# Value cache read in place, cache copies in long runs and in another order, squares moved to VectorE, in a one-core decoder step

## The chip, the cores and the metric

The kernel runs on one core of a Trainium2 chip. The metric is the time of one execution on the device in microseconds (us); three runs of the kernel before gave 1444.41 to 1447.12 us with a median of 1446.03 us. The profiled execution took 1444.41 us, and its span, from the first to the last recorded instruction, was 1442.4 us: 2.0 us of its time lie around the span.

A core has a matrix engine (PE, with its weight loads shown apart as PEld), a vector engine (DVE), an activation engine (ACT), a general engine (POOL) and a sync engine (SP) which here does nothing but issue transfers. Transfers issued by SP go to queue q1, by ACT to q10, by POOL to q0. All three are worked off by the same 16 DMA engines.

## The reference

One layer of a decoder for 256 prompt tokens and 8 sample tokens, all in 32-bit floats:

```python
z = rmsnorm(x) @ w_in                 # split into lru x, lru gate, q, k, v, two merge gates
# branch A: conv of width 4, RG-LRU scan, gelu gate, projection
# branch B: q and k RMS-normed per head, rotary on 32 of 128 dims, attention in 3 groups of 4 heads
#           (window, dilation) = (128,1), (512,4), (2048,16)
x += (sigmoid(g_lru) * b_lru + sigmoid(g_att) * b_att) @ w_out
x += moe(rmsnorm(x))                  # softmax router, top 4 of 32 experts, clamped SwiGLU
x += sigmoid(rmsnorm(x) @ w_ple_gate) * (ple @ w_ple)
```

The 8 sample tokens attend to caches of 128, 512 and 1024 past positions (every position, every 4th, every 16th). Each cache is also an output: the window moved on by one position with the new key and value at its end:

```python
k_all = concat([cache[:, :, 0], k]); v_all = concat([cache[:, :, 1], v])
news.append(stack([k_all[:, -wb:], v_all[:, -wb:]], axis=2))      # kv_g*_sample
```

So apart from the arithmetic the step copies some 54 MB from one place in DRAM to another.

## The kernel before, in words

Everything is written out by hand, engine by engine; the order of the instructions of each engine is the order of the code, and engines meet at semaphores.

SP loads the big operands of PE, 2 MB at a time, into a ring of six slots of 16 KB per partition. The projection `w_in` comes in 17 pieces of 4 output tiles each through slots 0 to 2; piece `p` is issued when piece `p - 3` is used up. PE makes 68 tiles of z (`z_tile`, line 533). Tiles 0 to 11 are q, 12 to 23 are k, 24 to 31 the lru input, 32 to 43 v, and from 44 on the gates. ACT copies each tile out of PSUM (`evac`, line 983), and for the 24 tiles of q and k it also writes the squares into `sq_qk` (line 977), which lies in slots 4 and 5.

After tile 13 and again after tile 25 PE sums these squares with a matmul of ones (`qk_sums`, line 561), ACT takes the roots in place (`qk_roots`, line 998), and DVE takes the reciprocal, scales, fetches the rotated halves by two transfers of POOL (lines 1536 and 1537) and applies the rotation (`normed`, lines 1238 to 1245). Behind `normed(0)` DVE spreads the sample queries (line 1251), for which `stream_scores(0)` on PE waits.

Slot 3, called `stream`, carries one after another the three key caches (`kt0` to `kt2`), the weights of the recurrence (`wrg`) and the three value caches (`vt0` to `vt2`). The host lays keys and values out so that each of the 128 partitions has one run of 16 KB (8 KB for the third). PE uses the values in `stream_values` (lines 580 and 583), which stands in its program behind attention steps 1, 2 and 3. The attention of the prompt has 8 steps; each step has scores (line 624), three z tiles, transposes (line 636) and the weighing of values (line 646).

ACT also issues the cache copies, 24 calls of `shift` (line 368: cache `g` of sample `b` without its first row, in rows of 4 KB: the row number modulo 16 is the outer dimension) and three calls of `shift_rest` (line 374: what is left of each cache at the end, 15 rows of each sample). The calls are strewn between its evacuations: `both(b)` copies caches 0 and 1 of sample `b`, `shift(act, 2, b)` the 4 MB of cache 2.

After the attention come the output projections (lines 716 and 739), the router, and 32 experts in a loop. Each expert takes six transfers of 2 MB (`load`, line 479) into the six slots; a slot is refilled as soon as PE has used it. Behind the experts SP loads `w_ple_gate` (line 398), PE makes the last eight tiles (line 951), DVE and ACT finish them, and SP stores the result in three parts (line 505). At the end SP waits until all copies have landed.

Of the kernel before, what the change touches and what calls it, by code (L numbers as in the profile page):

```python
# [14 lines left out]
P = 128  # L15
D = 1024
KT = D // P
NP, NS = 256, 8
T = NP + NS
# [3 lines left out]
NG = 3  # L23
NHEAD = NG * HPG
WB = (128, 512, 1024)
DIL = (1, 4, 16)
# [5 lines left out]
CH = 512  # L32
NPIECE = 17
RING = (5, 3, 2, 0, 1, 4)
SPREAD_AT = (2, 0, 2, 0)
# [17 lines left out]
ALU = mybir.AluOpType  # L53
# [178 lines left out]
def build(nc, a):  # L232

    with ExitStack() as ctx:
# [127 lines left out]
        def z_bank(n):  # L362
            return n % 4 if n < STEP else n % 2

        def shift(eng, g, b):

            n = (WB[g] - 1) // 16 * 16
            eng.dma_start(a[f"kvs{g}"][b, 0:n, :].rearrange("(r q) n -> q r n", q=16),
                          a[f"cache{g}"][b, 1:n + 1, :].rearrange("(r q) n -> q r n", q=16)).then_inc(S.kv_copy, 16)

# [10 lines left out]
        def _(sp):  # L381
# [9 lines left out]
            def piece(p):  # L391
# [3 lines left out]
                win(p, p % 3).then_inc(wins[p % 3], 16)  # L395

            def half(w, k0, view, sem):
                sp.dma_start(view.rearrange("p k n -> p (k n)"), w[k0 // 4]).then_inc(sem, 16)
# [22 lines left out]
            sp.wait_ge(S.gate_mm, 16)  # L421
            sp.dma_start(stream, a["vt0"]).then_inc(S.v0_in, 16)
            sp.dma_start(brt[:, :], a["b_router"]).then_inc(S.wr_in, 16)
            piece(14)
            sp.wait_ge(S.spv_mm, 1)
            sp.dma_start(stream, a["vt1"]).then_inc(S.v1_in, 16)
            piece(15)
            sp.wait_ge(S.spv_mm, 2)
            sp.dma_start(stream[:, 0:2048], a["vt2"]).then_inc(S.v2_in, 16)
            piece(16)  # L430
# [70 lines left out]
            half(a["w_ple_gate"], 0, wpg[0], S.wpg_in)  # L501
            half(a["w_ple_gate"], 4, wpg[1], S.wpg_in)
            for k0, k1 in ((0, 3), (3, 6), (6, 8)):
                sp.wait_ge(S.y_ok, k1)
                sp.dma_start(a["yT"][:, k0:k1, :], sgp[:, k0:k1, :]).then_inc(S.out_done, 16)
# [7 lines left out]
        def _(pe):  # L513
# [39 lines left out]
            def qk_sums(m):  # L553

                pe.wait_ge(S.sq_qk, 12 * (m + 1))
                for c in range(7):
                    i = 7 * m + c
                    n = min(CH, 12 * T - c * CH)
                    if i >= 3:
                        pe.wait_ge(S.qkn_ev, i - 2)  # L560
                    mm(PS[:, 4 + i % 3, 0:n], ones, sq_qk[m][:, c * CH:c * CH + n], start=True, stop=True).then_inc(S.qkn_mm, 1)
# [10 lines left out]
            def stream_values(g):  # L572

                pe.wait_ge((S.v0_in, S.v1_in, S.v2_in)[g], 16)
                for i in range(8 if g < 2 else 4):
# [381 lines left out]
        def _(act):  # L957
# [17 lines left out]

            def square(n, src):
                A(sq_qk[n // 12][:, n % 12 * T:(n % 12 + 1) * T], src, ACT.Square).then_inc(S.sq_qk, 1)
# [53 lines left out]
            act.wait_ge(S.z_evac, 4)  # L1031
            for n in range(4):
                square(n, Z[:, n, :])
            evacs(4, 8)
# [5 lines left out]
            evacs(14, 16)  # L1040
            shift(act, 2, 0)
            evacs(16, 20)
            both(3)
            evacs(20, 24)
            shift(act, 2, 1)
            evacs(24, 26)
            qk_roots(1)
            evacs(26, 28)
            both(4)
            evacs(28, 32)  # L1050
            shift(act, 2, 2)
            evacs(32, 36)
            both(5)
            evacs(36, 40)
            rows_out(0)
            shift(act, 2, 3)
            evacs(40, 44)
# [6 lines left out]
            for n in range(16):  # L1064
# [4 lines left out]
                A(dst, PS[:, 4 + n % 3, 0:T], ACT.Sigmoid, bias=feat[:, j, c:c + 1]).then_inc(S.gate_ev, 1)  # L1069
            both(6)  # L1070
            rows_out(1)
# [4 lines left out]
            for it in range(8):  # L1076
# [118 lines left out]
        def _(v):  # L1195
# [405 lines left out]
def layout(i):  # L1601
# [33 lines left out]
    for g in range(NG):  # L1635
        c = i[f"cache_kv_g{g}"][0]
        out[f"cache{g}"] = c.reshape(NS, WB[g], 2 * CH)
        v = c[:, ::DIL[g], 1].reshape(NS, SKEYS[g], CH)
        v = v.transpose(1, 0, 2) if g < 2 else v.reshape(NS // 2, 2, SKEYS[g], CH).transpose(1, 2, 0, 3)
        out[f"vt{g}"] = np.ascontiguousarray(v).reshape(P, -1)  # L1640
        out[f"kt{g}"] = np.ascontiguousarray(c[:, ::DIL[g], 0].transpose(3, 0, 2, 1)).reshape(P, -1)
# [50 lines left out]
```

## Time and profile before

| | |
|---|---|
| median of 3 runs | 1446.03 us |
| profiled execution | 1444.41 us, span 1442.4 us |
| PE busy | 1339.7 us (93%) |
| DVE busy | 375.8 us (26%) |
| ACT busy | 222.2 us (15%) |
| DMA | 530.38 MB, 368 GB/s over the span |
| queue of SP (q1) | 470.67 MB, 78.6% of the 16 engines' span |
| queue of ACT (q10) | 54.43 MB, 10.6% |
| queue of POOL (q0) | 4.76 MB, 1.0% |

A share of a queue is the time that its packets took, summed over all engines, as a part of 16 engines' span. A packet in these records is one run of contiguous bytes for the queues of SP and ACT. The mean granted clock of PE over the span is 0.988 of full speed.

### The profile page before, as it was taken

How to read it: one execution, taken by the hardware profiler on the slowest of the kernel's cores; microseconds unless marked ns; L12 is line 12 of the kernel's file. 1: busy time of each engine (PE TensorE's matmuls, PEld its weight loads, DVE VectorE, ACT ScalarE, POOL GpSimd, SP SyncE). 2: the span in 40 equal slices, each digit the busy share in tenths (PEclk: the TensorE clock that was granted, in tenths of full speed). 3: DMA queues.
4: the chain of work that ended last, by engine and by line, in shares of the span. 5: the costliest groups of instructions: out<-in, count | busy, mean ns of one | idle time of the engine just before them, and what ended most of it. 6: DMA issues, size and time to landing. Idle time of an engine off the chain costs nothing.

```text
span 1442.4 us, 15957 instructions
## 1 busy us (share of the span) xinstructions
PE 1339.7 (93%) x6663; PEld 680.7 (47%) x6663; DVE 375.8 (26%) x523; ACT 222.2 (15%) x395; POOL 17.2 (1%) x33
## 2 busy tenths in 40 slices
PE   6999999769998999999999999999999999999978
PEld 5787878658875333333333333333333233333327
DVE  3069715111223221221221212222122121211224
ACT  1212145224003011011010110101101011011011
POOL 0000111000000000000000000000000000000000
PEclk9999999889999999999999999999999999999999
DMA  9779999995713899999999999999999999999960
GB/s 383 289 252 396 335 383 345 295 391 195 288 63 149 345 429 426 429 427 427 429 429 428 427 429 428 429 427 429 428 428 428 428 429 429 428 428 429 427 294 31
DMA packets 50121, 530.38 MB, mean 368 GB/s; under 512 B 6029, under 2 KB 6173, under 8 KB 21221
## 3 DMA queue, kind: packets, MB, share of 16 engines
q1 hardware_dynamic: 34944, 470.67, 78.6%
q10 hardware_dynamic: 13717, 54.43, 10.6%
q0 software_dynamic: 1424, 4.76, 1.0%
q8 instruction: 27, 0.44, 0.1%
q14 instruction: 9, 0.07, 0.0%
HBM read 525.08 MB, written 58.38 MB: 404 GB/s over the span
## 4 chain that ended last, share of the span: by engine, by line
DMA 47%; PE 45%; DVE 3%; ACT 2%; ACTq 1%; issue 1%; SPq 0%; POOL 0%; DVEq 0%
DMA ring<-in_wexp 45%; PE PS L799 17%; PE PS L533 12%; PE PS L716 3%; PE PS L951 2%; PE PS L739 2%; DMA ring<-in_vt 1%; DVE ring L1238 1%; ACTq L374 1%; PE PS L546 1%; PE PS L814 1%; PE PS L845 1%; PE PS L611 1%; DMA ring<-in_win 1%; PE PS L771 1%
## 5 line engine op out<-in xcount | busy, mean ns | idle before, releaser
L799 PE MATMUL PS<-ring,Zb 128*64 128x512 f32 x3072 | 687.3, 597 | 42.7 <-DMA ring<-in_wexp 39.5
L799 PEld LDWEIGHTS PS<-ring,Zb 128*64 128x64 f32 x3072 | 210.6, 137 | 470.1 <-issue 371.2
L533 PE MATMUL PS<-hT,ring 128*128 128x264 f32 x1024 | 233.1, 387 | 0.0
L533 PEld LDWEIGHTS PS<-hT,ring 128*128 128x128 f32 x1024 | 193.8, 191 | 32.8 <-issue 0.4
L1475 DVE COPY Zb<-PS 64x512 f32<-64x512 f32 x32 | 21.9, 683 | 317.7 <-PE PS L799 317.7
L1154 ACT ACTIVATE Zb<-Zb 128x512 f32<-128x512 f32 x32 | 20.1, 629 | 449.9 <-DVE Zb L1453 449.9
L1146 ACT ACTIVATE Zb<-PS 128x512 f32<-128x512 f32 x32 | 19.1, 597 | 362.6 <-PE PS L828 362.6
L1443 DVE TENSOR_TENSOR xc<-xc,PS 128x528 f32<-128x528 f32 x68 | 47.6, 700 | 104.5 <-PE PS L845 95.6
L845 PE MATMUL PS<-Zb 128*128 128x264 f32 x240 | 69.5, 412 | 0.0
L845 PEld LDWEIGHTS PS<-Zb 128*128 128x128 f32 x240 | 40.6, 189 | 52.6 <-issue 48.7
L1464 DVE TENSOR_SCALAR Zb<-PS 128x512 f32<-128x512 f32 x32 | 22.1, 691 | 155.0 <-PE PS L799 155.0
L814 PE MATMUL PS<-Zb 128*64 128x512 f32 x256 | 61.2, 599 | 0.5 <-ACT Zb L1136 0.5
L1453 DVE TENSOR_SCALAR Zb<-PS 128x512 f32<-128x512 f32 x32 | 22.1, 691 | 150.0 <-PE PS L799 150.0
L1238 DVE RECIPROCAL ring<-ring 128x3168 f32<-128x3168 f32 x2 | 39.9, 19952 | 39.6 <-ACT ring L998 39.6
L805 PE MATMUL PS<-cst,Zb 128*128 128x128 f32 x256 | 42.0, 287 | 7.8 <-ACT Zb L1146 6.2
L983 ACT ACTIVATE Zb<-PS 128x264 f32<-128x264 f32 x64 | 24.9, 388 | 156.3 <-PE PS L533 137.5
L805 PEld LDWEIGHTS PS<-cst,Zb 128*128 128x128 f32 x256 | 26.8, 140 | 42.1 <-issue 25.2
L824 PE MATMUL PS<-Zb,cst 1*64 1x512 f32 x256 | 34.8, 613 | 0.0
L828 PE MATMUL PS<-Zb 8*64 8x512 f32 x128 | 34.4, 613 | 0.0
L951 PE MATMUL PS<-hT,ring 128*128 128x264 f32 x128 | 30.6, 403 | 3.3 <-issue 3.3
L814 PEld LDWEIGHTS PS<-Zb 128*64 128x64 f32 x256 | 16.9, 136 | 33.2 <-issue 32.3
L739 PE MATMUL PS<-hT,ring 128*128 128x264 f32 x128 | 29.5, 386 | 0.0
(228 smaller groups left out, 797.9 us busy)
## 6 DMA issues: line engine op xcount, KB each, us to landing
ring<-in_wexp SPq DMA_DIRECT2D x192, 2048.0 KB, 24.4
ring<-in_win SPq DMA_DIRECT2D x17, 2048.0 KB, 11.7
out_kvs<-in_cache ACTq DMA_DIRECT2D x8, 4032.0 KB, 38.7
out_kvs<-in_cache ACTq DMA_DIRECT2D x8, 1984.0 KB, 20.4
ring<-in_kt SPq DMA_DIRECT2D x2, 2048.0 KB, 14.1
ring<-in_vt SPq DMA_DIRECT2D x2, 2048.0 KB, 15.6
ring<-in_w_br_lru SPq DMA_DIRECT2D x2, 2048.0 KB, 13.9
ring<-in_w_out SPq DMA_DIRECT2D x2, 2048.0 KB, 10.3
```

The costliest lines, as they stand in the source:

```text
L533: last = mm(PS[:, z_bank(n), 0:T], w[:, k, t * P:(t + 1) * P], hT[:, k, :], start=(k == 0), stop=(k == KT - 1))
L716: last = mm(PS[:, bank + m % 4, 0:T], weights(k)[:, m * P:(m + 1) * P], src[:, k, :], start=(k == 0), stop=(k == nk - 1))
L739: last = mm(PS[:, 4 + m % 4, 0:T], wout[k // 4][:, k % 4, m * P:(m + 1) * P], hT[:, k, :], start=(k == 0), stop=(k == KT - 1))
L799: last = mm(PS[CAP * h:CAP * (h + 1), bank, :], src[:, k, f:f + CAP], w[:, k, h * CH:(h + 1) * CH], start=(not seeded and slot % 2 == 0 an ...
L805: last = nc.tensor.transpose(PS[:, bank, j * P:(j + 1) * P], src[:, j * P:(j + 1) * P], ident)
L814: mm(PS[CAP * h:CAP * (h + 1), 5, :], pick[:, b, o * CAP:(o + 1) * CAP], hrow[:, b, h * CH:(h + 1) * CH], start=(b == 0), stop=False)
L824: last = mm(PS[CAP * h:CAP * (h + 1), bank, :], ones[at:at + 1, 0:CAP], brow[at:at + 1, h * CH:(h + 1) * CH], start=True, stop=False)
L828: last = mm(PS[CAP * h:CAP * (h + 1), 5, :], pick[0:NS, 2, o * CAP:(o + 1) * CAP], hrow[0:NS, 2, h * CH:(h + 1) * CH], start=False, stop=True)
L845: last = mm(PS[:, 2 + t, 0:T], yb[:, c:c + P], gpickT[:, :], start=True, stop=True)
L951: last = mm(PS[:, PG_AT[m], 0:T], wpg[k // 4][:, k % 4, m * P:(m + 1) * P], hT[:, k, :], start=(k == 0), stop=(k == KT - 1))
L1238: link(nc.vector.reciprocal(sq_qk[m], sq_qk[m]))
L1443: TT(x, x, PS[:, at:at + 2, 0:T], ALU.add).then_inc(S.added, 1)
```

## The change

Four things are changed together.

1. The copies: `shift` takes the rows of a cache as 16 contiguous stretches instead of 16 interleaved ones. As built, cache 2 of a sample goes in 64 runs of 16128 floats (64.5 KB) instead of 1008 runs of 4 KB, cache 1 in 32 runs of 62 KB, cache 0 in 16 runs of 28 KB.
2. The host no longer lays out the values. SP reads them from the caches themselves; each run is now the 2 KB of values of one position. The third load is split into two, one per half of the partitions.
3. The order of the copies: `both` is called earlier, `shift(act, 2, b)` later. Samples 6 and 7 of cache 2 and the three `shift_rest` are issued by SP, behind the loads of `w_ple_gate` and when PE has finished the first of its last eight tiles.
4. The squares: ACT no longer writes them. DVE squares all 12 tiles of q (and of k) with one instruction at the head of `normed`, and `qk_sums` waits for that.

```diff
+EARLY = 6
 def shift(eng, g, b):
-    eng.dma_start(a[f"kvs{g}"][b, 0:n, :].rearrange("(r q) n -> q r n", q=16),
+    eng.dma_start(a[f"kvs{g}"][b, 0:n, :].rearrange("(q r) n -> q (r n)", q=16),
...
+def cached_v(g):
+    return a[f"cache{g}"].rearrange("b (k r) n -> k b r n", r=DIL[g])[:, :, 0, CH:2 * CH]
-sp.dma_start(stream, a["vt0"]).then_inc(S.v0_in, 16)
+sp.dma_start(vts, cached_v(0)).then_inc(S.v0_in, 16)
...
-sp.dma_start(stream[:, 0:2048], a["vt2"]).then_inc(S.v2_in, 16)
+for odd in range(2):
+    sp.dma_start(vts2[64 * odd:64 * odd + 64, :, :], cached_v(2)[:, odd::2, :]).then_inc(S.v2_in, 16)
 half(a["w_ple_gate"], 4, wpg[1], S.wpg_in)
+sp.wait_ge(S.pg_mm, 1)
+for g in range(NG):
+    shift_rest(sp, g)
+for b in range(EARLY, NS):
+    shift(sp, 2, b)
 def qk_sums(m):
-    pe.wait_ge(S.sq_qk, 12 * (m + 1))
+    pe.wait_ge(S.sq_qk, m + 1)
 def evac(n):
-    if n < 24:
-        square(n, PS[:, z_bank(n), 0:T])
 for it in range(8):
...
-                if it == 1:
-                    both(7)
-                if it < 4:
-                    shift(act, 2, it + 4)
-                if it == 4:
-                    for g in range(NG):
-                        shift_rest(act, g)
+                if it in (1, 2, 4):
+                    shift(act, 2, it + 2 if it < 3 else 5)
 def normed(m):
+    v.wait_ge(S.z_evac, 12 * (m + 1))
+    TT(sq_qk[m], zz, zz, ALU.mult).then_inc(S.sq_qk, 1)
     v.wait_ge(S.qkn_ev, 7 * (m + 1))
```

On DVE, around the normalisation of q and k, the kernel before has (`ring` is where the squares lie, `Zb` holds z):

```order
L1238 RECIPROCAL ring<-ring 128x3168
L1239 SCALAR_TENSOR_TENSOR Zb<-Zb,gqk,ring 128x3168
L1243 TENSOR_TENSOR ring<-ring,Zb 32x3168
L1244 TENSOR_TENSOR Zb<-Zb 32x3168
L1245 TENSOR_TENSOR Zb<-Zb,ring 32x3168
L1251 COPY Zb<-Zb 128x4x8 x3
L1238 RECIPROCAL ring<-ring 128x3168
```

and the changed one, in its own line numbers:

```order
L1237 TENSOR_TENSOR ring<-Zb 128x3168
L1240 RECIPROCAL ring<-ring 128x3168
L1241 SCALAR_TENSOR_TENSOR Zb<-Zb,gqk,ring 128x3168
L1245 TENSOR_TENSOR ring<-ring,Zb 32x3168
L1246 TENSOR_TENSOR Zb<-Zb 32x3168
L1247 TENSOR_TENSOR Zb<-Zb,ring 32x3168
L1253 COPY Zb<-Zb 128x4x8 x3
L1237 TENSOR_TENSOR ring<-Zb 128x3168
L1240 RECIPROCAL ring<-ring 128x3168
```

The squares of k (the second L1237) stand behind the whole rotation of q and the three copies of the sample queries.

On ACT, from the weighing of attention step 1 to that of step 2 and the copy behind it, the kernel before has (L1027 is the evacuation of a weighing, L983 that of a z tile, L1015 the exponentials, L1023 the transposed weights):

```order
L1027 ACTIVATE attT<-PS 128x128
L368 DMA out_kvs<-in_cache 16x7x1024
L368 DMA out_kvs<-in_cache 16x31x1024
L368 DMA out_kvs<-in_cache 16x63x1024
L983 ACTIVATE Zb<-PS 128x264
L1015 ACT_TABLE_LOAD
L1015 ACTIVATE ring,sm<-ring,sm 128x384
L983 ACTIVATE Zb<-PS 128x264
L1023 ACTIVATE ring<-PS 128x384
L983 ACTIVATE Zb<-PS 128x264
L1027 ACTIVATE attT<-PS 128x128
L368 DMA out_kvs<-in_cache 16x63x1024
```

and the changed one:

```order
L1034 ACTIVATE attT<-PS 128x128
L369 DMA out_kvs<-in_cache 64x16128
L990 ACTIVATE Zb<-PS 128x264
L1022 ACT_TABLE_LOAD
L1022 ACTIVATE ring,sm<-ring,sm 128x384
L990 ACTIVATE Zb<-PS 128x264
L1030 ACTIVATE ring<-PS 128x384
L990 ACTIVATE Zb<-PS 128x264
L1034 ACTIVATE attT<-PS 128x128
L369 DMA out_kvs<-in_cache 64x16128
```

The 4 MB copies behind steps 1 and 2 stay where they were, as 64 runs instead of 16 times 63; the two smaller ones have left.

## Rows read from the trace of the kernel before

**Rows 1.** The page: the chain that ended last, by engine and by line.
```profile
DMA 47%; PE 45%; DVE 3%; ACT 2%; ACTq 1%; issue 1%; SPq 0%; POOL 0%; DVEq 0%
DMA ring<-in_wexp 45%; PE PS L799 17%; PE PS L533 12%; PE PS L716 3%; PE PS L951 2%; PE PS L739 2%; DMA ring<-in_vt 1%; DVE ring L1238 1%; ACTq L374 1%; PE PS L546 1%; PE PS L814 1%; PE PS L845 1%; PE PS L611 1%; DMA ring<-in_win 1%; PE PS L771 1%
```

**Rows 2.** The chain in order of time: start us, us, what.
```profile
247.77 21.12 DMA ring<-in_vt
...
1120.95 25.86 DMA ring<-in_wexp
```

**Rows 3.** Timeline, 108 to 153 us: start us, us, engine line op, [idle before <-releaser].
```profile
108.36 0.39 ACT L983 ACTIVATE Zb<-PS 128x264 f32<-128x264 f32 x1
...
110.15 3.45 DVE L1243 TENSOR_TENSOR ring<-ring,Zb 32x3168 f32<-32x3168 f32 x1 [13.39 <-DMA ring<-Zb]
...
114.99 5.51 PE L561 MATMUL PS<-ring,cst 128*128 128x512 f32 x14
...
120.59 0.39 DVE L1251 COPY Zb<-Zb 128x32 f32<-128x32 f32 x3
...
141.28 3.52 DVE L1239 SCALAR_TENSOR_TENSOR Zb<-Zb,gqk,ring 128x3168 f32<-128x3168 f32 x1
...
152.59 3.45 DVE L1243 TENSOR_TENSOR ring<-ring,Zb 32x3168 f32<-32x3168 f32 x1 [7.79 <-DMA ring<-Zb]
```

**Rows 4.** Timeline: scores at the head of steps 2, 4, 6; first projection; ACT's stall.
```profile
247.64 0.94 PE L624 MATMUL PS<-Zb 128*128 128x128 f32 x6
...
288.51 0.94 PE L624 MATMUL PS<-Zb 128*128 128x128 f32 x6
...
301.17 18.98 ACTq L374 DMA_DIRECT2D out_kvs<-in_cache  x3
...
329.62 0.83 PE L624 MATMUL PS<-Zb 128*128 128x128 f32 x6
...
356.28 28.65 PE L716 MATMUL PS<-Zb,ring 128*128 128x264 f32 x128
```

**Rows 5.** Timeline, 245 to 270 us.
```profile
245.78 1.93 PE L580 MATMUL PS<-ring 128*8 128x128 f32 x64
...
245.89 2.45 ACTq L368 DMA_DIRECT2D out_kvs<-in_cache  x3
...
247.77 0.33 SPq L426 DMA_DIRECT2D ring<-in_vt  x1
...
251.35 0.88 POOL L1562 DMA_DIRECT2D out_hp<-lt  x1 [30.89 <-DVE lt L1328]
...
260.30 0.58 ACTq L368 DMA_DIRECT2D out_kvs<-in_cache  x1
268.94 3.60 PE L580 MATMUL PS<-ring 128*8 128x128 f32 x64 [8.68 <-DMA ring<-in_vt]
```

**Rows 6.** DMA views of 112-114, 233-235, 94-96, 258-264, 900-1200 us: packets, MB, share.
```profile
q1 hardware_dynamic: 39, 0.64, 78.1%
q10 hardware_dynamic: 39, 0.16, 20.4%
...
DMA packets 180, 0.74 MB, mean 369 GB/s; under 512 B 0, under 2 KB 0, under 8 KB 180
...
DMA packets 139, 0.57 MB, mean 285 GB/s; under 512 B 0, under 2 KB 0, under 8 KB 139
...
DMA packets 64, 0.26 MB, mean 44 GB/s; under 512 B 18, under 2 KB 18, under 8 KB 53
...
DMA packets 8856, 128.47 MB, mean 428 GB/s; under 512 B 1000, under 2 KB 1000, under 8 KB 1020
```

**Rows 7.** DMA issues of the whole span: tile, engine, count, KB each, us to landing.
```profile
xc<-in_xT POOLq DMA_DIRECT2D x1, 1056.0 KB, 25.4
```

**Rows 8.** Timeline, 1407 us to the end.
```profile
1407.02 9.04 PE L951 MATMUL PS<-hT,ring 128*128 128x264 f32 x32 [3.30 <-issue]
...
1424.94 15.38 SPq L505 DMA_DIRECT2D out_yT<-Zb  x3
```

More of the change, by code:

```diff
@@ L367, in shift @@
             n = (WB[g] - 1) // 16 * 16
-            eng.dma_start(a[f"kvs{g}"][b, 0:n, :].rearrange("(r q) n -> q r n", q=16),
-                          a[f"cache{g}"][b, 1:n + 1, :].rearrange("(r q) n -> q r n", q=16)).then_inc(S.kv_copy, 16)
+            eng.dma_start(a[f"kvs{g}"][b, 0:n, :].rearrange("(q r) n -> q (r n)", q=16),
+                          a[f"cache{g}"][b, 1:n + 1, :].rearrange("(q r) n -> q (r n)", q=16)).then_inc(S.kv_copy, 16)
         def shift_rest(eng, g):
@@ L425, in _ @@
             sp.wait_ge(S.spv_mm, 1)
-            sp.dma_start(stream, a["vt1"]).then_inc(S.v1_in, 16)
+            sp.dma_start(vts, cached_v(1)).then_inc(S.v1_in, 16)
             piece(15)
             sp.wait_ge(S.spv_mm, 2)
-            sp.dma_start(stream[:, 0:2048], a["vt2"]).then_inc(S.v2_in, 16)
+            for odd in range(2):
+                sp.dma_start(vts2[64 * odd:64 * odd + 64, :, :], cached_v(2)[:, odd::2, :]).then_inc(S.v2_in, 16)
             piece(16)
@@ L572, in stream_values @@
             def stream_values(g):
-                pe.wait_ge((S.v0_in, S.v1_in, S.v2_in)[g], 16)
+                pe.wait_ge((S.v0_in, S.v1_in, S.v2_in)[g], 32 if g == 2 else 16)
                 for i in range(8 if g < 2 else 4):
@@ L974, in _ @@
             A(nsp[:, 1, :], nsp[:, 0, :], ACT.Ln, bias=ones[:, 0:1]).then_inc(S.nsp, 1)
-            def square(n, src):
-                A(sq_qk[n // 12][:, n % 12 * T:(n % 12 + 1) * T], src, ACT.Square).then_inc(S.sq_qk, 1)
             def evac(n):
                 act.wait_ge(S.z_done, n + 1)
-                if n < 24:
-                    square(n, PS[:, z_bank(n), 0:T])
                 A(Z[:, n, :], PS[:, z_bank(n), 0:T], ACT.Copy).then_inc(S.z_evac, 1)
@@ L1031, in _ @@
             act.wait_ge(S.z_evac, 4)
-            for n in range(4):
-                square(n, Z[:, n, :])
             evacs(4, 8)
@@ L1040, in _ @@
             evacs(14, 16)
-            shift(act, 2, 0)
+            both(3)
             evacs(16, 20)
-            both(3)
+            both(4)
             evacs(20, 24)
-            shift(act, 2, 1)
+            both(5)
             evacs(24, 26)
@@ L1048, in _ @@
             evacs(26, 28)
-            both(4)
+            both(6)
             evacs(28, 32)
-            shift(act, 2, 2)
+            both(7)
             evacs(32, 36)
-            both(5)
+            shift(act, 2, 0)
             evacs(36, 40)
             rows_out(0)
-            shift(act, 2, 3)
+            shift(act, 2, 1)
             evacs(40, 44)
@@ L1069, in _ @@
                 A(dst, PS[:, 4 + n % 3, 0:T], ACT.Sigmoid, bias=feat[:, j, c:c + 1]).then_inc(S.gate_ev, 1)
-            both(6)
+            shift(act, 2, 2)
             rows_out(1)
@@ L1637, in layout @@
         out[f"cache{g}"] = c.reshape(NS, WB[g], 2 * CH)
-        v = c[:, ::DIL[g], 1].reshape(NS, SKEYS[g], CH)
-        v = v.transpose(1, 0, 2) if g < 2 else v.reshape(NS // 2, 2, SKEYS[g], CH).transpose(1, 2, 0, 3)
-        out[f"vt{g}"] = np.ascontiguousarray(v).reshape(P, -1)
         out[f"kt{g}"] = np.ascontiguousarray(c[:, ::DIL[g], 0].transpose(3, 0, 2, 1)).reshape(P, -1)
```

## The prediction, made before the result was known

> **What bounds the kernel now.** I read the chain of waits first, then the same chain in order of time, then the timeline wherever the chain leaves PE, then the DMA views there. The chain is 45% PE and 47% DMA, and nearly all of the DMA is expert weights [rows 1]. In the expert loop each expert costs one such wait of 25.86 us and a few us of PE [rows 2], and the engines move 428 GB/s [rows 6]: that part is bound by bytes, which the change leaves alone. No copy is in flight there, before or after. The loop starts when the work in front of it is done, so whatever the change gains or loses in the first 356 us moves everything behind it, rigidly. In front PE is busy nearly always, and three places count: the sums of squares, where PE now waits for ACT and shall wait for DVE; the wait of 21.12 us on the chain for the second value load [rows 2]; and ACT's stall in issuing the last copies [rows 4]. The fourth place is the end.
>
> **The squares.** Removed are 24 squares of about 0.3 us on ACT, which wait for PE anyway: nothing. Added are two products of 128x3168 on DVE. The nearest row is the one of the same size, 3.52 us [rows 3]. For q it runs while PE still has tiles 12 and 13 to make (two tiles take twice as long as the square): hidden. For k it isn't. Tile 23 is out at 108.75 us (108.36 + 0.39) and PE is ready for the sums at 114.99, but DVE is in the rotation of q: it waits 13.39 us for the rotated halves, starts at 110.15 and ends its third copy at 120.98 [rows 3]. From the landing to that end are 10.83 us. The landing should come sooner, since smaller copies are queued in that stretch (`both(4)`, `both(5)` instead of `both(3)` and a 4 MB one); the second rotation shows a wait of 7.79 us, which would put the landing at 104.55 [rows 3]. I take 107. Then the copies end at 117.8, the square at 121.4 with its signals, and the sums start 6.5 to 7 us late; the ends are 4 and 10 us. PE is also slow right after a long wait. The 8.68 us for values are followed by 3.60 us for a group that took 1.93 us just before [rows 5]; over the step that is some 2.5 us (below). I add 2, and the reciprocal behind the sums moves along. **Squares: +9, between +4 and +13.** Behind the waiting sums stand all further z tiles, so nothing hides it.
>
> **ACT's stall.** Issuing three `shift_rest` took 18.98 us of ACT's time, while PE needed its exponentials [rows 4]. Two steps take 26.66 us without disturbance (356.28 - 329.62) and took 41.11 us with it (329.62 - 288.51); 0.3 us of that is an extra transpose. The change issues them on SP at the end, and the copies left to ACT are 64 runs each instead of 1008, so I expect no stall in their place. **-14.2**, between -14.2 and -10 if some issue time stays.
>
> **The second value load.** Steps 2 and 3 took 40.87 us (288.51 - 247.64), of which 3.0 us are the values' own matmuls: 11.2 us are lost, 8.68 of them waiting until 268.94 and the other 2.5 in PE's slow start behind it [rows 4, 5]. What happens there: SP issues the load at 247.77. At 251.35 POOL begins to store the last state, 4 bytes at a time. From 258 to 264 us the 16 engines move only 44 GB/s [rows 6], and the load, whose bytes had nearly all gone before, gets its last ones after that.
>
> How the queues share matters now. From 112 to 114 us both had work: 39 packets of 16 KB from SP and 39 of 4 KB from ACT, 78.1% of the time against 20.4% [rows 6]. So the engines take packets in turn, whatever their size. After the change ACT's packets are of 64.5 KB. At 26.8 GB/s per engine (428 / 16, [rows 6]) one takes 2.4 us, and a 4 MB copy has four per engine, 9.6 us. The value load has 64 packets of 2 KB per engine, where it had 8 of 16 KB. A 4 KB packet takes at most 178 ns (16 engines times 2 us by 180 packets), so 85 ns for 2 KB is my estimate: 5.4 us in all. Bytes per turn turn round: a copy used to take a fifth of the time, and now hardly lets the values through. On the old clock: the copy issued at 245.89 has the engines until about 257, and some 4 to 12 of the 64 packets pass. Then the small stores take about 8 us (258 to 266). At 260.30 ACT issues the next copy [rows 5]; PE doesn't hold it up, since it stands behind the weighing of step 2, before the values are waited for. It takes 9.6 us in the midst. The residual load of 1056 KB [rows 7] takes 2.5 us, the values' remaining packets 5. 258 + 8 + 9.6 + 2.5 + 5 is 283, a wait of 22.7 us instead of 8.7. **+14.** The lower end is -11.2, when no wait is left; the upper +20, when the small stores take as long as the gap from 251 to 269 allows. The third load (32 packets per engine) has three z tiles to cover it and its copy is through by then; the first is issued a whole step before it is needed; both are hidden.
>
> The Trainium skill, "DMA: Bandwidth & Descriptors", section "Queues, rings and completion order", has an engine drain a packet of typically 9 to 17 descriptors before it changes the queue. By that a turn of SP would carry nine or more of the 2 KB runs, and the load would pass within four to seven turns. The 39 against 39 speak against it, as the rows count single runs of 4 and 16 KB. The same page, section "Latency and other measured facts", measures 164 GB/s for row pitches of 2 MiB; the eight runs of a partition lie 2 MiB apart here. By that the load would take 13 us instead of 5 and the sum would be 1463; no row shows such a pitch.
>
> **The end.** PE finishes the first of its last tiles at about 1411.5 (half of 1407.02 to 1416.06), and the last store is issued at 1440.3 [rows 8]. In between SP now puts 1.47 MB of rests and 8.26 MB of copies in front of the stores. At 428 GB/s they take 22.7 us and are through by 1437, hidden. At 369 GB/s, what copies alone reached in 233 to 235 us [rows 6], they take 26.4, end at 1440, and the stores of 0.8 MB behind them cost up to 2 us. **+1**, between 0 and +7 (285 GB/s, the slowest stretch of copies alone [rows 6]: 34 us).
>
> **The sum.** The profiled execution took 1444.4 us, span 1442.4 and 2.0 around it. 1444.4 + 9 - 14.2 + 14 + 1 = 1454.2. It was 1.6 us below the median of the runs, so for a median I add 1.6 and say 1455.5. Alone it can lie between 1449 and 1463.
>
> **The rivals.**
> - *The values come through as now.* If a run of 64.5 KB doesn't keep the engine to itself (the rows show only 4 against 16 KB), copies and values share by bytes, the small stores stay what holds the load up, and +14 becomes about 0. For it: the load's bytes had passed before the stall, and what ended the wait was the stores, not the copies. Against it: equal counts in every stretch with both queues. Time 1455.5 - 14 = 1441.5, faster or the same. It decides as soon as the second value load lands before 269 us plus the 9 of the squares.
> - *The values pass before the small stores* (a turn carries many short runs). The whole loss of 11.2 goes: 1455.5 - 25 = 1430.5. Only the counts of 39 speak against it.
> - *The copies stick out at the end.* They must be done in 27 us, 363 GB/s, and copies alone have shown 369 and 285 [rows 6]. At 285 the end moves by 7 instead of 1: 1461.5.
> - *The strided reads are slow*: they run at the 285 GB/s that is the slowest row of an undisturbed queue, or worse, so 7.4 us or more for 2.1 MB instead of 5.4, on top of everything in front: 1457.5 and up. No row shows a read with gaps.
>
> **How the numbers follow.** The forecast 0.49, values as now 0.29, values early 0.06, the end sticks out 0.10, slow strided reads 0.06. Within 0.2% (2.9 us around 1446.0) is about what a measurement of this kernel can tell from no change. Faster: two thirds of the second case, all of the third, 0.01 of the rest: 0.27. The same: the rest of the second, 0.05 of the forecast: 0.14. Slower: 0.59. The range from 1436 to 1464 leaves out the third case and the tails of the others, somewhat under 2 in 10.
>
> **What would show it.** In the profile of the changed kernel: the sums of squares of k start at 121 us behind a wait for DVE, not at 115. No long issue of ACT at step 4; steps 4 and 5 take 27 us. The wait of PE in front of the second value load is over 20 us and ends after the copy issued at step 2 has landed; in 2 us with both queues at work the counts are equal and ACT's share is far the larger. The last copies land before 1440 plus the shift. The prediction is wrong if the second value load waits under 12 us, and its mechanism is wrong if that wait is long though no copy is in flight.

## The result

| | before | changed |
|---|---|---|
| median on one chip (runs) | 1445.22 us (4) | 1481.53 us (4) |
| lowest to highest | 1444.11 to 1447.12 | 1479.91 to 1485.53 |
| ratio, 95% interval | | 1.0254, 1.023 to 1.0277 |
| span of the profiled execution | 1442.4 us | 1478.6 us |

The change makes the kernel 36 us slower. The direction was forecast, the size was not: 1455.5 us, with a range that ended at 1464.

The page after, beside [rows 1]: queues, the chain, the largest wait of PE outside the experts, the value load among the DMA issues.

```profile
q1 hardware_dynamic: 37701, 480.40, 79.0%
q10 hardware_dynamic: 1120, 44.70, 8.7%
...
DMA 49%; PE 42%; DVE 6%; ACT 2%; issue 1%; SPq 0%; POOL 0%; DVEq 0%; ACTq 0%
DMA ring<-in_wexp 44%; PE PS L811 16%; PE PS L545 9%; DMA ring<-in_cache 3%; PE PS L728 3%; DVE ring L1240 3%; PE PS L963 2%; PE PS L751 2%; DMA ring<-Zb 2%; PE PS L558 1%; PE PS L826 1%; PE PS L573 1%; PE PS L857 1%; PE PS L623 1%; DMA ring<-in_win 1%
...
L592 PE MATMUL PS<-ring 128*8 128x128 f32 x128 | 5.5, 346 | 34.7 <-DMA ring<-in_cache 34.7
...
ring<-in_cache SPq DMA_DIRECT2D x2, 2048.0 KB, 35.0
```

The reader is to see two new links: the value load (`ring<-in_cache`, 3%) and DVE with its rotation (`ring<-Zb` 2%, L1240 up from 1% to 3%). ACTq has gone from 1% to 0%.

The timeline of the changed kernel (start us, us, engine, line, operation, [idle before <-what ended it]; in its numbers the sums are L573, the sample keys' scores L580, the values L592, a step's scores L636, the sample's own product of query and key L678, the last tiles L963; on the side of the transfers L369 issues a copy, L375 the rests, L431 the second values, L517 the result):

```profile
125.12 7.31 PE L573 MATMUL PS<-ring,cst 128*128 128x512 f32 x14 [9.65 <-DVE ring L1237]
...
159.42 1.08 PE L580 MATMUL PS<-ring,Zb 128*8 128x64 f32 x64 [1.50 <-DMA ring<-in_kt]
...
178.99 0.32 PE L678 MATMUL PS<-cst,prod 128*8 128x1 f32 x24 [4.06 <-DVE prod L1257]
...
263.15 0.52 ACTq L369 DMA_DIRECT2D out_kvs<-in_cache  x1
264.90 0.94 PE L636 MATMUL PS<-Zb 128*128 128x128 f32 x6
265.03 0.38 SPq L431 DMA_DIRECT2D ring<-in_cache  x1
268.61 0.88 POOL L1564 DMA_DIRECT2D out_hp<-lt  x1 [30.89 <-DVE lt L1330]
277.56 0.52 ACTq L369 DMA_DIRECT2D out_kvs<-in_cache  x1
312.19 3.60 PE L592 MATMUL PS<-ring 128*8 128x128 f32 x64 [34.67 <-DMA ring<-in_cache]
331.15 0.94 PE L636 MATMUL PS<-Zb 128*128 128x128 f32 x6
357.69 0.83 PE L636 MATMUL PS<-Zb 128*128 128x128 f32 x6
...
1435.31 9.05 PE L963 MATMUL PS<-hT,ring 128*128 128x264 f32 x32 [3.25 <-issue]
1440.83 2.92 SPq L375 DMA_DIRECT2D out_kvs<-in_cache  x3
1443.81 1.24 SPq L369 DMA_DIRECT2D out_kvs<-in_cache  x2
1453.23 15.38 SPq L517 DMA_DIRECT2D out_yT<-Zb  x3
```

Against [rows 4] and [rows 8] this gives the balance:

| stretch | before | changed | difference | forecast |
|---|---|---|---|---|
| start to the scores of step 2 | 247.64 | 264.90 | +17.3 | +9 |
| step 2 to step 4 | 40.87 | 66.25 | +25.4 | +14 |
| steps 4 and 5 | 41.11 | 26.54 | -14.6 | -14.2 |
| step 6 to the last tiles | 1077.40 | 1077.62 | +0.2 | 0 |
| last tiles to the end | 35.4 | 43.3 | +7.9 | +1 |

The sum is 36.2 us, the difference of the spans. Three terms were forecast too small, none had the wrong sign, and the loop of the experts moved rigidly.

### The profile page after: what moved, and what is told of

Same layout as the page of the kernel before. It is cut to its first block, busy times and chain, and to the rows that moved or that the text cites. A ratio compares the mean times of both kernels' runs of the same rounds, so it can differ in the third digit from the quotient of the medians.

```text
span 1478.6 us, 15938 instructions
## 1 busy us (share of the span) xinstructions
PE 1341.4 (91%) x6663; PEld 680.5 (46%) x6663; DVE 382.6 (26%) x525; ACT 215.3 (15%) x371; POOL 17.2 (1%) x33
## 4 chain that ended last, share of the span: by engine, by line
DMA 49%; PE 42%; DVE 6%; ACT 2%; issue 1%; SPq 0%; POOL 0%; DVEq 0%; ACTq 0%
DMA ring<-in_wexp 44%; PE PS L811 16%; PE PS L545 9%; DMA ring<-in_cache 3%; PE PS L728 3%; DVE ring L1240 3%; PE PS L963 2%; PE PS L751 2%; DMA ring<-Zb 2%; PE PS L558 1%; PE PS L826 1%; PE PS L573 1%; PE PS L857 1%; PE PS L623 1%; DMA ring<-in_win 1%
## 5 line engine op out<-in xcount | busy, mean ns | idle before, releaser
L545 PE MATMUL PS<-hT,ring 128*128 128x264 f32 x1024 | 233.9, 388 | 0.0
L1240 DVE RECIPROCAL ring<-ring 128x3168 f32<-128x3168 f32 x2 | 39.9, 19954 | 17.6 <-ACT ring L1005 17.6
L592 PE MATMUL PS<-ring 128*8 128x128 f32 x128 | 5.5, 346 | 34.7 <-DMA ring<-in_cache 34.7
L963 PE MATMUL PS<-hT,ring 128*128 128x264 f32 x128 | 30.6, 402 | 3.2 <-issue 3.2
```

Source lines behind the costliest of these rows:

```text
L545: last = mm(PS[:, z_bank(n), 0:T], w[:, k, t * P:(t + 1) * P], hT[:, k, :], start=(k == 0), stop=(k == KT - 1))
L963: last = mm(PS[:, PG_AT[m], 0:T], wpg[k // 4][:, k % 4, m * P:(m + 1) * P], hT[:, k, :], start=(k == 0), stop=(k == KT - 1))
L1240: link(nc.vector.reciprocal(sq_qk[m], sq_qk[m]))
```

## The experiments

Each was timed against the kernel before on its own chip, where that took 1448.18, 1449.22, 1447.27 and 1449.33 us (four chips); the ratio is to that, with its 95% interval behind it. To compare variants of different chips I use the ratios and the traces; one trace is one execution, and can lie some us off the median.

### The squares

**a_sq_act**: the changed kernel with the squares back on ACT.

```diff
+if n < 24: square(n, PS[:, z_bank(n), 0:T])           # ACT, in evac
...
-TT(sq_qk[m], zz, zz, ALU.mult).then_inc(S.sq_qk, 1)   # DVE, in normed
```

> The changed kernel with the squares of q and k back on ACT. Theory: the whole shift of 17.3 us that the changed kernel has at the head of its attention steps (scores of step 2 at 264.90 instead of 247.64) comes from the squares, by the wait of 9.65 us for DVE and what follows it (slow PE, the key load and the products that come late). Expected: scores of step 2 at 248 to 250 us, time about 17 us shorter, 1464. Rival: half of the 17.3 us comes from the copies in long runs (the rotated halves and the third key load land late because of them): then the scores of step 2 stand at 254 to 258 and the time is 8 to 11 us shorter.

Measured: 1469.47 us (ratio 1.0151, 1.0118 to 1.0183), by the ratios some 15 us better than the changed kernel. The sums start at 115.12 again, the scores of step 2 at 249.19, 15.7 us sooner. The wait for values stays, 36.19 us. So all but 1.6 of the 17.3 us in the head go with the squares; the rival, that half of them stays whoever squares, is out.

**b_sq_dve**: the kernel before with the squares on DVE, the reverse edit.

> The kernel before with the squares of q and k on DVE, nothing else. Theory: the sums of k wait 9 to 10 us for DVE, whose square stands behind the rotation of q; with PE slow behind the wait and the reciprocal of k starting later, everything from there is 14 to 17 us late, and as nothing takes it up the time is 13 to 17 us longer, 1458 to 1463. Rival: steps 2 and 3, which wait for a load, take part of it up, since the loads are issued ahead: then the time is only 5 to 9 us longer.

Measured: 1462.44 us (1.0088, 1.0062 to 1.0115), 13 us by itself. The chain in order of time (start us, us, what), with nothing else of the change in the kernel:

```profile
97.60 12.74 DMA ring<-Zb
...
110.43 3.46 DVE ring L1238
...
121.26 3.37 DVE ring L1230
...
124.67 5.33 PE PS L561 x8
```

The square (L1230) stands behind the landing of the rotated halves, three products and the spread of the queries. In this trace, which at 1469.05 us is 6.6 above the median, the scores of step 2 come at 267.71, 20 us later than in [rows 4]: PE also waits 8.42 us for the product of queries and keys (L666), which comes after the second rotation. ACT's stall (19.34 us) and the wait for values (9.78 us) are those of before.

**a_sq_first**: the changed kernel with DVE's square of k between the scaling of q and its rotation.

```diff
-    TT(sq_qk[m], zz, zz, ALU.mult).then_inc(S.sq_qk, 1)
+    if m == 0:
...
+        TT(sq_qk[0], zz, zz, ALU.mult).then_inc(S.sq_qk, 1)
...
     v.wait_ge(S.qk_normed, m + 1)
+    if m == 0:
...
+        v.wait_ge(S.z_evac, 24)
+        TT(sq_qk[1], kk, kk, ALU.mult).then_inc(S.sq_qk, 1)
     v.wait_ge(S.rot_in, 32 * (m + 1))
```

> The changed kernel with DVE's square of k moved ahead of the rotation of q, so that it doesn't stand behind the landing of the rotated halves; the square of q stays where it is. Theory (what costs is the place behind the landing, not the engine): the square runs at 108.8 to 112.4 us, the sums of k start at 115 to 116 without a wait, the scores of step 2 start some 10 to 17 us sooner, as with the squares on ACT; 1468 to 1473. Rival (DVE's load itself delays the head: the rotation of q comes 1.5 us later and the queries spread wait behind it, the loads of keys wait next): less than half is got back, 1475 or above.

The timeline of DVE and PE:

```profile
108.96 3.46 DVE L1247 TENSOR_TENSOR ring<-Zb 128x3168 f32<-128x3168 f32 x1 [11.86 <-ACT Zb L990]
...
123.20 1.93 PE L580 MATMUL PS<-ring,Zb 128*8 128x128 f32 x64 [2.31 <-DVE Zb L1258]
...
304.08 3.60 PE L592 MATMUL PS<-ring 128*8 128x128 f32 x64 [38.79 <-DMA ring<-in_cache]
```

The sums start at 115.38 without a wait, the scores of step 2 at 252.68, 12.2 us sooner: most of what the squares cost was their place in DVE's order, and this half of the theory holds. The other 5.0 us of the 17.3 stay, among them waits of 2.31 us for the sample queries and 2.55 for the third keys. The time is another matter: median 1482.5 us (1.0241, 1.0207 to 1.0275), no better than the changed kernel and above the 1468 to 1473 that were expected. In the profiled run, its fastest (1474.04 us), the wait for values is 38.79 instead of 34.67 us and gives back a third of the gain. What took the rest in its slower runs (up to 1486.27) no trace here shows; it stays open.

### ACT's stall

**b_rest_sp**: the kernel before with only the three rests moved to SP at the end.

```diff
+sp.wait_ge(S.pg_mm, 1)
+for g in range(NG): shift_rest(sp, g)
...
-if it == 4:
-    for g in range(NG): shift_rest(act, g)
```

> The kernel before with one edit: the three shift_rest are issued by SP behind the load of w_ple_gate, when PE has finished the first of its last eight tiles. Theory: ACT's stall of 18.98 us goes, steps 4 and 5 take 27 us instead of 41.1, and 1.5 MB at the end are hidden: time 13 to 15 us shorter, 1431 to 1433. Rival: the stall is one of ACT's queue being full of 4 KB runs, and the next copy or evacuation inherits it: steps 4 and 5 stay over 35 us, time within 6 us of before.

Measured: 1433.12 us (0.9865, 0.9827 to 0.9904). The stall is gone: steps 4 and 5 take 26.53 us instead of 41.11. The wait for values stays (9.16 us). By the medians this one part of the change is worth 16 us.

### How the queues share

**b_runs64k**: the kernel before with copies in long runs. **b_values2k**: the kernel before with values read in 2 KB runs.

```diff
-    ....rearrange("(r q) n -> q r n", q=16)        # b_runs64k
+    ....rearrange("(q r) n -> q (r n)", q=16)
...
-sp.dma_start(stream, a["vt1"])                     # b_values2k
+sp.dma_start(vts, cached_v(1))
```

> The kernel before with the copies in runs of 28 to 64.5 KB, nothing else; the values in runs of 16 KB. Theory: two effects against each other. ACT's stall at the rests goes, since its queue holds 64 runs per copy instead of 1008: 13 us less. The second value load needs eight turns beside packets of 2.4 us and stands in longer small stores: PE waits 25 to 33 us instead of 8.7, 16 to 24 more. Sum 3 to 12 us longer. Rival 1: long runs are only a gain (fewer descriptors): 10 us or more shorter. Rival 2: the stall stays, for it is the outer dimension of 15 that costs the time: then 16 to 24 us longer.

> The kernel before with the values read in place in runs of 2 KB, nothing else; the copies keep their runs of 4 KB and their order. Theory (turns): the second load needs 64 turns per engine, each beside a 4 KB packet, 0.25 us: 16 us of turns and 10 or more in the small stores; PE waits 22 to 27 us instead of 8.7, time 12 to 18 us longer. Rival (the number of runs doesn't matter, only bytes and the small stores): the wait stays at 8 to 12 us and the time within 3 us.

Measured: long runs 1466.91 us (1.0101, 1.007 to 1.0132), short values 1453.32 us (1.0014, 0.9993 to 1.0036). In the first the wait is 33.24 us, and its head is late too: the scores of step 2 come at 256.88, 9.2 us later than in [rows 4], with waits of 3.06 us for the sample queries and 4.28 for the third keys in front of them. The timeline of the second:

```profile
291.73 3.60 PE L585 MATMUL PS<-ring 128*8 128x128 f32 x64 [29.71 <-DMA ring<-in_cache]
...
325.20 3.51 ACTq L374 DMA_DIRECT2D out_kvs<-in_cache  x3
```

Either edit alone makes the wait about 30 us, where [rows 5] has 8.68. The 12 to 18 us expected of the second didn't come: with 21 us more of waiting its median is only 4 us longer than that of its chip. In the trace steps 2 and 3 take 63.14 us, 22.3 more, but steps 4 and 5 take 26.53, 14.6 less, as the stall in ACT's issue fell from 18.98 us [rows 4] to 3.51 (3.27 in the first). My reading is that the copies drain while PE waits, and ACT finds room in its queue. In the changed kernel this exchange isn't to be had, since its rests are issued at the end.

**a_runs4k** and **a_values16k** are the reverse: the changed kernel with copies in 4 KB runs, and with values in the host's layout of 16 KB.

> The changed kernel with the copies in runs of 4 KB again, all else as changed. Theory (queues take packets in turn, so 64.5 KB against 2 KB starves the values): the values get a third of the engines instead of a thirtieth, the second value load takes 16 us of turns and some 10 us in the small stores, PE waits 14 to 18 us instead of 34.7, and the time falls by 17 to 21 us to about 1462; at the end the copies stick out a little further. Rival 1 (the gapped reads of 2 KB are slow by themselves): the wait stays over 30 us. Rival 2 (the small stores took longer in the changed kernel for reasons of their own): the wait stays over 28 us and the stretch in which the engines move under 100 GB/s stays 17 us long.

> The changed kernel with the three value loads in the host's layout again (one run of 16 KB per partition), copies still in runs of 64.5 KB. Theory: eight turns instead of 64, so the load needs eight turns: four of them stand beside the first copy, the rest fall into the small stores; PE waits 8 to 14 us instead of 34.7, time 1455 to 1462. Rival 1 (gapped reads slow by themselves): the same gain, 20 to 27 us; this run doesn't tell it from the theory, the run with short copies does. Rival 2 (small stores): the wait stays over 28 us.

Measured: 1469.16 us (1.0133, 1.0109 to 1.0158) with a wait of 26.38 us, and 1479.0 us (1.0207, 1.0181 to 1.0232) with one of 32.98. Both waits were expected far shorter (14 to 18 and 8 to 14 us), so neither half alone is the cause. Why 4 KB runs bring so little, the trace tells: from 270 to 284 us the engines of a_runs4k move 107 GB/s on average, and only 347 of the load's 1024 packets have passed by 284. The others take turns with the next copy. DMA queues of a_runs4k from 291 to 294 us (packets, MB, share of the 16 engines), then of the changed kernel from 270 to 272, and behind them two rows of a_runs4k's timeline:

```profile
q10 hardware_dynamic: 196, 0.79, 67.8%
q1 hardware_dynamic: 197, 0.40, 34.4%
...
q10 hardware_dynamic: 16, 1.03, 149.4%
q1 hardware_dynamic: 16, 0.03, 5.0%
...
106.31 3.45 DVE L1245 TENSOR_TENSOR ring<-ring,Zb 32x3168 f32<-32x3168 f32 x1 [9.61 <-DMA ring<-Zb]
...
299.64 3.60 PE L592 MATMUL PS<-ring 128*8 128x128 f32 x64 [26.38 <-DMA ring<-in_cache]
```

A packet's whole time counts in the window in which it starts, so a share can pass 100%.

196 packets of 4 KB against 197 of 2 KB: turn by turn, as [rows 6] with 39 and 39. By the Trainium skill, "DMA: Bandwidth & Descriptors", section "Queues, rings and completion order", an engine drains a packet of some 9 to 17 descriptors per turn; bundles of equal size in both queues would give equal counts as well. But beside the 64.5 KB runs 16 packets of 2 KB pass in a turn, one per engine, where bundles would bring nine or more per engine: against these runs the rows speak for turns of one.

The row at 106.31 belongs to the head. With the copies in the order of the change but in runs of 4 KB the rotated halves are used 4.6 us sooner than with long runs (110.88), the sums start at 120.54, and the scores of step 2 at 260.64 instead of 264.90. Some 4 us of the head's 17.3 are thus the long runs, which delay the halves behind which the square stands.

### The small stores and the copy in flight

Where do the 47.1 us of the value load, from issue to landing, go? DMA queues of the changed kernel from 265 to 276, 276 to 290 and 290 to 304 us, two rows each, and from 304 to 312.2 us, one row:

```profile
q10 hardware_dynamic: 52, 3.35, 130.9%
q1 hardware_dynamic: 32, 0.07, 1.8%
...
q1 hardware_dynamic: 78, 0.16, 40.9%
...
q10 hardware_dynamic: 18, 0.19, 16.0%
...
q10 hardware_dynamic: 65, 3.94, 74.8%
...
q1 hardware_dynamic: 90, 0.18, 5.5%
...
q1 hardware_dynamic: 893, 2.56, 83.5%
```

The load has 1024 packets, on SP's queue q1. While the copy issued at 263.15 runs (q10), 32 pass. Then for 14 us hardly anything moves, and 78 pass. Then the copy issued at 277.56 takes 14 us with its 64 packets, and 90 of SP pass. Only after that do 893 get through, in 8.2 us. The 14 nearly dead us, 46 GB/s on average, begin when the small pieces of POOL's stores, issued from 268.61 on, are at work: from 276 to 282 us 20 packets of its queue, together under 0.01 MB. The 893 are packets of SP's whole queue: the load's 1024 and 16 markers of its end, less the 200 that passed before, leave 840, and some 50 belong to the piece of `w_in` behind it.

The windows of the changed kernel, 276 to 294 us (length; busy time and instructions of PE, PEld, DVE, ACT, POOL; granted clock, DMA share, GB/s):

```profile
276.00:282.00 6.00, 1.51 (x10) 1.21 (x8) 0.00 (x0) 0.67 (x2) 0.00 (x0) 1.00 0.51 7
282.00:288.00 6.00, 0.00 (x0) 0.00 (x0) 0.00 (x0) 0.00 (x0) 0.00 (x0) 0.52 1.27 74
288.00:294.00 6.00, 0.00 (x0) 0.00 (x0) 0.00 (x0) 0.00 (x0) 0.00 (x0) 0.50 0.91 222
```

7 GB/s while SP's queue, and from 277.56 on ACT's too, have large transfers to move: more than POOL's own queue is held up. That the stores do it, and not something else at that time, the next runs show by moving them. The Trainium skill, "DMA: Bandwidth & Descriptors", section "Specifications", says that below 512 B an engine reads, modifies and writes back, and section "Back-pressure in remote DMA" says, of transfers between cores, that stalled writes also stop the same engine's other queues. The trace agrees with such a halt here, on a store of one core to its own memory; that read-modify-write is its cause no run here shows.

Four kernels take these two pieces apart.

```diff
+po.wait_ge(S.spv_mm, 3)        # hp_late: the small stores wait for the third weighing
 po.dma_start(a["hp"] ...
...
-if it in (1, 2, 4): shift(act, 2, it + 2 if it < 3 else 5)   # copy_late
+if it in (1, 3, 4): shift(act, 2, it + 2 if it == 1 else it + 1)
```

The first edit also moves what stands behind the stores on POOL, the residual load of 1056 KB, so its effect is that of both. **a_hp_late** is the changed kernel with the first edit, **a_copy_late** with the second, **a_hp_copy** with both.

> The changed kernel with the same one wait more on POOL. It separates what the small stores add to the wait of 34.67 us from what the turns of the long copies add. Theory (stores 12 to 17 us of it, the next copy's 9.6 us a second term that remains only if the load hasn't got through when that copy comes): the wait falls to 5 to 18 us; 1455 to 1466. Rival (turns with packets of 64.5 KB are nearly all of it): wait 25 us or more, 1473 or above.

> The changed kernel with its three copies of the third cache in the loop issued at steps 1, 3 and 4 instead of 1, 2 and 4: none is queued while the second value load waits behind the small stores. Theory (that copy's four packets per engine of 2.4 us or more are a term of the wait): wait 20 to 26 us instead of 34.67, 1469 to 1474. Rival (the load waits only for the stores, and the copy passes beside it): wait 32 to 35 us, 1479 to 1482.

> The changed kernel with both edits on the second value load: POOL's small stores after the weighing of the third group, and the copies of the loop at steps 1, 3 and 4. Alone they took 15.3 and 11.2 us off the wait of 34.67. Theory (two terms that add): wait 6 to 11 us, 1453 to 1460. Rival (either one gives the load the same free stretch, and they don't add): wait 15 to 20 us, 1462 to 1466.

| | us | ratio, interval | wait for the second values |
|---|---|---|---|
| changed | 1481.53 | 1.0254, 1.023 to 1.0277 | 34.67 us |
| a_hp_late | 1464.37 | 1.0114, 1.0098 to 1.0131 | 19.42 us |
| a_copy_late | 1470.94 | 1.0156, 1.0139 to 1.0173 | 23.45 us |
| a_hp_copy | 1456.94 | 1.006, 1.004 to 1.0081 | 6.68 us |

The values' line in the timeline of a_hp_copy:

```profile
288.97 3.60 PE L592 MATMUL PS<-ring 128*8 128x128 f32 x64 [6.68 <-DMA ring<-in_cache]
```

The stores, with the residual load behind them, are 15.3 us of the wait, the second copy 11.2, and they add: 34.67 - 15.3 - 11.2 = 8.2, measured 6.7. In a_hp_late the engines no longer fall silent between 276 and 282 us (166 to 656 GB/s in each 2 us), so the dead stretch went with the stores. What remains are the first copy and the load's own packets: in a_hp_copy 64 packets of the copy and 32 of the load pass from 268 to 280 us, and nearly all the others of the load in the 9 us behind.

**b_hp_late**: the kernel before with the first edit.

> The kernel before, with one wait more on POOL: the stores of the last state in pieces of 4 and 32 bytes, and the residual load behind them, start only after the weighing of the third group, so after all values have been waited for. Theory (the small stores hold every queue's packets up, and are the 8.68 us in front of the second value load): that wait goes to 0 to 2 us, ACT's stall of 18.98 us becomes shorter or stays, since less of the engines is lost before it; about 11 us faster, 1433 to 1439. Rival (the load is late because the copies take turns with it): the wait stays at 5 us or more and the time within 3 us of before. Second rival (the stores stall whatever stands at their new place, the weights of the state's part and the rests): the wait goes, but ACT's stall grows and PE waits elsewhere for a load; time as before.

Its timeline (ACTq L374 issues the rests, L636 are the transposes):

```profile
261.71 1.93 PE L580 MATMUL PS<-ring 128*8 128x128 f32 x64
...
279.41 0.88 POOL L1563 DMA_DIRECT2D out_hp<-lt  x1 [57.44 <-PE PS L583]
...
291.39 30.04 ACTq L374 DMA_DIRECT2D out_kvs<-in_cache  x3
...
323.69 1.54 PE L636 MATMUL PS<-cst,ring 128*128 128x128 f32 x6 [23.92 <-DVE ring L1312]
```

Measured: 1448.05 us (1.0009, 0.9999 to 1.002), no gain. PE no longer waits for values, and steps 2 and 3 take 29.57 us, 11.3 less. But the slow stretch of the stores (121 GB/s from 284 to 296 us) now lies where ACT issues the rests, whose issue grows from 18.98 to 30.04 us; PE's transposes wait 23.92 us for DVE, which needs ACT's exponentials, and steps 4 and 5 take 52.76 us, 11.7 more. The issue ends at 321.43 us, in [rows 4] at 320.15: PE came sooner, ACT's queue didn't. The second rival was right: the same loss at another place.

### The end

**a_no_tail**: the changed kernel without the five copies at the end (those rows of the caches aren't written).

> The changed kernel without the five copies that SP issues at the end (the rests of the three caches and samples 6 and 7 of cache 2 are not written). Theory: the result's stores stand behind them in SP's queue and the copies run at under 370 GB/s, so the end falls back to 35.4 us from the start of the last eight tiles, as before (it is 43.3 now): time 7.5 to 8.5 us shorter, 1473.5. Rival: part of the 8 us is PE or DVE being held up by the copies (instruction fetches, for one): the tiles would then end earlier too; they should not, as they take 21.5 us in both.

Measured: 1475.09 us (1.0184, 1.0164 to 1.0204), by the medians 6.4 us less than the changed kernel and by the ratios 10. Its last tiles in the timeline, and then the windows of the changed kernel over the copies (the last number is GB/s):

```profile
1437.83 8.84 PE L957 MATMUL PS<-hT,ring 128*128 128x264 f32 x32 [3.83 <-issue]
...
1443.00:1447.00 4.00, 4.00 (x20) 3.42 (x19) 1.64 (x1) 1.76 (x2) 0.00 (x0) 1.00 0.95 320
...
1465.00:1470.00 5.00, 1.17 (x6) 0.65 (x4) 1.98 (x5) 0.42 (x1) 0.00 (x0) 1.00 0.88 284
```

The span of a_no_tail ends at 1473.0, 35.2 us after its last tiles began, as in the kernel before (35.4) and not as in the changed one (43.3). So the 7.9 us at the end are what the five copies cost, and PE isn't held up by them.

### Two combinations

**a_all**: the changed kernel with the square of k ahead of the rotation, the small stores later, and the copies at steps 1, 3 and 4. **b_best**: the kernel before with the rests on SP at the end and the small stores later.

> The changed kernel with the three edits together (square of k ahead of the rotation of q, small stores later, copies at steps 1, 3 and 4). If head and values are separate losses, about 12 us less than the kernel with the last two alone, 1441 to 1449; what then is left above the best version (1421.4) is the tail's 6 to 8 us, the rest of the value wait and the slower keys. Rival (an earlier head meets the same copies in flight and gives its gain back at the value load): within 4 us of the kernel with the last two alone.

> The kernel before with two edits: the three rests of the copies go on SP's queue at the end, and POOL's small stores wait for the weighing of the third group. If the two losses are separate (ACT's stall 14 us of the path, the small stores 11 us), their sum is about 25 us less what the end gives back: 1419 to 1424. If the stores only move their stall to the weights of the next part, 1428 to 1434, as with the rests alone.

a_all takes 1444.38 us (0.9973, 0.9952 to 0.9993), 12.6 us less than a_hp_copy on the same chip, as expected: with most of the wait for values gone (7.05 us are left), the gain in the head is kept. So the change can be brought to where the kernel before is, and a little below, but not to b_best, which takes 1421.42 us (0.9823, 0.9806 to 0.9839). Timeline of b_best from the second values to the small stores, and its windows behind them:

```profile
260.93 1.93 PE L583 MATMUL PS<-ring 128*8 128x128 f32 x64
...
262.79 1.56 PE L627 MATMUL PS<-Zb 128*128 128x256 f32 x6
...
278.63 0.88 POOL L1563 DMA_DIRECT2D out_hp<-lt  x1 [57.45 <-PE PS L586]
...
285.00:290.00 5.00, 5.00 (x27) 4.30 (x26) 2.78 (x3) 0.89 (x3) 0.00 (x0) 1.00 0.98 73
290.00:295.00 5.00, 5.00 (x27) 4.39 (x26) 2.06 (x3) 0.60 (x2) 0.00 (x0) 1.00 0.45 69
```

The slow stretch of the stores is still there (73 and 69 GB/s), but PE is busy all through it. The stores' edit hides behind ACT's stall: alone the two edits give 16 and 0 us, together 26.

## Why the prediction was wrong

**Squares, forecast +9, measured +17.3.** The mechanism was right: PE waits for DVE, which stands behind the rotated halves. Mis-sized were the landing and what follows. I took 107 us for it; the halves were used at 110.88, no sooner than in [rows 3]. The order of the copies did bring what I expected of it, as a_runs4k shows with 106.31; what the term left out is that the copies in front of the halves now go in long runs, which takes it back. With signals and the square the sums begin 10.1 us late, not 6.5 to 7. The slow matmuls behind the wait cost 1.8, as taken. Not in the sum at all were a wait of 1.50 for the third keys, one of 4.06 for the product of queries and keys (0.76 before), and PE's slow start after it: "the reciprocal behind the sums moves along" had a consumer whose wait I didn't price.

**ACT's stall, forecast -14.2, measured -14.6.** This term was right, and b_rest_sp shows it alone (steps 4 and 5 in 26.53 us).

**Second value load, forecast +14, measured +25.4.** The order of events was right: copy, small stores, next copy, the load's own packets. The terms were the miss. The small stores were taken at 8 us from their stretch in the kernel before; here the dead stretch is 14 us, and a_hp_late takes 15.3 off the wait, the residual load included. It isn't the long packets alone that stretch it, since a_runs4k has the same 14 us with 4 KB copies; why it is longer than before stays open. The next copy was taken at 9.6 us from 428 GB/s; its 64 packets took 14 us, as all queues together moved 338 GB/s and 0.61 MB of the residual load was among it, and a_copy_late gives 11.2. The rest, residual and own packets, was 7.5 us and took 8.2. Shifted by the later head the forecast landing is 283 + 17.3 = 300.3; it came at 312.1. The first copy ended 0.7 us later than 258 + 17.3, and with 6, 4.4 and 0.7 us of the other terms this makes the 11.8. I had also let 4 to 12 packets per engine pass beside the first copy; two did (32 over 16 engines).

**The end, forecast +1, measured +7.9.** I took 369 to 428 GB/s and kept 285 as a rival with a chance of 0.10 and a price of +7. In windows of 4 to 5 us the stretch ran at 284 to 403 GB/s, and from 1440 to 1472 us at 301 on average. The stores behind were taken as 0.8 MB and up to 2 us; they are 1.08 MB, and from 1472 us to the end the engines moved 173 GB/s, so they took over 6. That rival came out in its size, but only a part of it by its own mechanism. The test that the last copies land before 1440 plus the shift of 28.3 us failed too: their packets run to about 1472.

**The rivals.** Values as now and values early fell: the wait is 34.67 us. Slow strided reads fell as a main cause, with a small part in the size: in a_hp_copy, with hardly anything beside it, 610 packets of the load passed from 282 to 286 us, 105 ns each on an engine instead of the 85 taken. At that pace all 1024 need 6.7 us, between the 5.4 of the sum and the 7.4 of that rival. The 164 GB/s of the Trainium skill, "DMA: Bandwidth & Descriptors", section "Latency and other measured facts", stand for a pitch from one partition's row to the next in copies between HBM tensors; here the 2 MiB lie between the runs of one partition, and the same window shows 1.25 MB in 4 us, 312 GB/s. Equal turns, which the whole value term rests on, held, and so did three tests of the prediction: steps 4 and 5 in 27 us, equal counts in 2 us with both queues at work (16 and 16), and a long wait that ended only after the copy issued at step 2 had passed. But every size was read from undisturbed stretches and applied to one in which three transfers met, and all errors had the same sign. The range up to 1464 took them as independent. (The sum 1454.2 with 1.6 for the median is 1455.8, where 1455.5 was written.)

## What to carry to other kernels

A term that is a stretch of dead or shared DMA time grows when its neighbours change: take its size from the same company of transfers, or widen the upper end of the whole sum. Before shifting work to an engine look at what stands ahead of it in that engine's order and price every consumer behind it, not only the first. A stall and a wait that drain the same queue are one loss in two places, so test an edit together with the edit that uncovers it, as with b_best.

## What was not expected of the hardware

- Two stores in pieces of 4 and 32 bytes bring all 16 engines to 7 GB/s over 6 us (74 over the next 6) in the changed kernel, 44 GB/s over 6 us in the kernel before [rows 6]; with the residual load behind them they cost 15.3 us of PE's time in the one and nothing in b_best.
- Packets of one contiguous run take equal turns from 2 to 16 KB (196 and 197, 39 and 39). With 64.5 KB against 2 KB the changed kernel shows 16 and 16 in 2 us (from 270), and 65 and 90 in 14 us.
- The time that ACT needs to issue the same three rests is 3.27, 3.51, 18.98, 19.34 or 30.04 us. It is short where PE had waited long before, and the two kernels with 18.98 and 30.04 us end it at nearly the same time (320.15 and 321.43), which fits a queue that must drain first; no run shows how full the queue was. On SP's queue at the end it is 2.92 us.
- Copies in long runs delay a small load of another queue: the rotated halves are used at 110.88 us beside long runs and at 106.31 beside runs of 4 KB in the same order.
- After a wait of 34.67 us the granted clock is 0.50, the lower level of 1.2 GHz, and the 64 matmuls of 1.93 us take 3.60. By 320 us it is 1.00 again.
